# Decoder block, one core per 128 tokens: halo products by output columns, x turned on chip, masks and final gain loaded later, four orders changed

## Chip, cores and metric

One Trainium2 chip, all 8 cores, one launch. The metric is device time in microseconds (us) of the slowest core. Each core computes 128 of the 1024 tokens from start to end; the cores exchange nothing.

## What is computed

```python
h = rms_norm(x, g_mix)
cb, cc, cx, q, k, v, gate_c, gate_a = split(h @ w_in)          # 1024 -> 6656 columns
conv = (cb * causal_depthwise_conv(cc * cx, conv_w)) @ w_conv_out     # 3 taps
q, k = partial_rotary(q), partial_rotary(k)                    # 16 query heads, 4 key heads
attn = sliding_window_sink_attention(q, k, v, sinks) @ w_attn_out     # window 128
x = x + (sigmoid(gate_c) * conv + sigmoid(gate_a) * attn) @ w_o
h = rms_norm(x, g_ffn)
x = x + (silu(h @ w_gate) * (h @ w_up)) @ w_down               # 2816 wide
out = rms_norm(x, g_final)
```

The three taps reach two tokens back, so each core also needs `cc * cx` for the last two tokens of the block before its own: the halo. It needs keys and values of that block too.

## The kernel before, in words

All weights come as one stream of 36 chunks of 2 MB (the last is 1 MB), in the order of `STREAM`: kv, cc0, cx0, q0, q1, cc1, cx1, cb0, cb1, gc0, gc1, ga0, ga1, co0, ao0, co1, ao1, wo0, wo1, then gate, up and down chunks g0, u0, ... d5. SyncE (SP) issues them into six raw slots; a slot is filled again once the chunk in it is multiplied (`chunk_done`). ScalarE (ACT) rounds each half chunk to fp32r (`w_hi`, three slots, so three chunks ahead of TensorE), VectorE (DVE) writes the remainder into the raw slot (`w_lo`), and TensorE (PE) multiplies three times: high by high, low by high, high by low. A chunk is 24 matmuls of 128x512.

Every engine runs one list written out by hand, with a semaphore wait ahead of each step that needs another engine. Pieces of smaller work stand between the chunks, or by `between=` after the first half of one:

- Warm-up: 26 matmuls on zeros while the first data load. They end where the kv matmuls begin.
- `halo_half(name, half)`: the two halo tokens by four of the eight k rows of a cc or cx chunk, in fp32, at four column tiles of the array at once. The four tiles take two output quarters of 256 columns each, for two halves of k. `leave_halo` (ACT) copies each of the four results out with the factor `rstd_halo`, `turn_halo` (PE) adds the two halves of k and turns cc and cx by the table `halo_pick`, and `gate_halo` (DVE) multiplies them into `u_t`.
- `sum_squares`: two matmuls sum the squares for the token norms. A third (with the table `halo_rows`) moves the factor of the last two tokens to where the halo needs it.
- Softmax of four groups of heads g: `score(g)` on PE, `softmax_start(g)` on ACT and DVE, `softmax_exp(g)` on ACT, `softmax_end(g)` on DVE, `turn_probs(g)` on PE, `leave_probs(g)` on ACT, `mask_probs(g)` on DVE, `weigh_values(g)` on PE. Between these DVE makes the `w_lo` of chunks needed some 10 us later (`split_after`).
- FFN: `act_pair` p on DVE (up times silu), turned on PE in the middle of the next chunk (`turn_act`), split by ACT and DVE (`b_hi`, `b_lo`).
- x for the residual is loaded behind the chunk gc0, the final gain behind wo0; both are 512 KB.

Of the kernel before, what the change touches and what calls it, by code (L numbers as in the profile page):

```python
# [18 lines left out]
ALU = mybir.AluOpType  # L19
# [52 lines left out]
WARM_UP = 26  # L72


TURNS = ["k", "q0", "q1", "p0", "u0", "p1", "p2", "u1", "p3", "cb0",
# [10 lines left out]
TABLE = {"keep_cur": P, "take_cur": P, "halo_rows": P, "halo_pick": 2 * HALO_TOKENS, "prev_bias": 1, "rope_cos": 2 * ROT,  # L86
# [10 lines left out]
def block_kernel(nc, x_own_d, xt_own_d, xt_prev_d, w_stream, g_final_d, first_table_d, table_d, out_d):  # L97
    with ExitStack() as ctx:
# [12 lines left out]
        for i in range(RAW_SLOTS):  # L111
# [38 lines left out]
        halo_c = tanh_c[:, 0:N].rearrange("p (w n) -> p w n", w=2)  # L150
# [9 lines left out]
        table = sb("table", [P, sum(TABLE.values())])  # L160
        ident, gain = columns(first_table, FIRST_TABLE)
        keep_cur, take_f, halo_rows, halo_pick, prev_bias, rope_cos, rope_sin, taps, sink = columns(table, TABLE)
# [6 lines left out]
        rms = sb("rms", [P, 4])  # L169
        rstd = sb("rstd", [P, 4])  # L170
        half_rstd = sb("half_rstd", [P, 1])
        rstd_halo = sb("rstd_halo", [P, 1])
        halo_cx = sb("halo_cx", [P, 4, HALO_TOKENS])
# [9 lines left out]
        x_loaded = sem("x_loaded")  # L183
        xt_loaded, xt_prev_loaded = ([sem(f"{n}_loaded{half}") for half in range(2)] for n in ("xt", "xt_prev"))
        first_table_loaded, table_loaded, final_loaded = (
            sem(n) for n in ("first_table_loaded", "table_loaded", "final_loaded"))
# [13 lines left out]
        halo_rstd_done, halo_rstd_ready = sem("halo_rstd_done"), sem("halo_rstd_ready")  # L200
# [11 lines left out]
        halo_turned, halo_cx_ready, halo_u = sem("halo_turned"), sem("halo_cx_ready"), sem("halo_u")  # L212
# [9 lines left out]
        halo_ps = sum_ps[:, N:N + 8 * HALO_TOKENS].rearrange("p (k r) -> p k r", r=HALO_TOKENS)  # L222
# [49 lines left out]
        def _(sp):  # L272
# [72 lines left out]
        def _(pe):  # L345
# [94 lines left out]
            for _ in range(WARM_UP):  # L440
                last = nc.tensor.matmul(sum_ps[:, 0:N], b_hi[:, 0, :], b_hi[:, 0:4, :], start=True, stop=True)  # L441
            last.then_inc(warmed_up, 1)
# [4 lines left out]
            def halo_half(name, half):  # L447

                i = AT[name]
                pe.wait_ge(*part_loaded(i, half))  # L450
                for step in range(2):
                    for j in range(4):
                        rows = slice(HALO_COLS * j, HALO_COLS * (j + 1))
                        k, col = 4 * half + 2 * (j // 2) + step, j % 2 * 2 * P
                        last = nc.tensor.matmul(halo_out[HALO_OF.index(name)][rows, 0:2 * P], halo[:, k, :],  # L455
                                                w_raw[i % RAW_SLOTS][:, k * N + col:k * N + col + 2 * P],
                                                start=(half == 0 and step == 0), stop=(half == 1 and step == 1))
                last.then_inc(halo_done, 1)
# [23 lines left out]
            def sum_squares():  # L482
                pe.wait_ge(ones_ready, 1)
                pe.wait_ge(square_sums, 6)
                for which in range(2):
                    last = nc.tensor.matmul(wide_ps[:, which:which + 1], token_squares[which][:, 0:P], ones[:],
                                            start=True, stop=True)
# [6 lines left out]
            def squares_and_halo():  # L494
                sum_squares()
                halo_half("cx0", 0)
# [23 lines left out]
            def score(g):  # L520
                pe.wait_ge(k_t_ready, 1)
                pe.wait_ge(q_t_ready, g // 2 + 1)
                if g == 0:

                    pe.wait_ge(halo_rstd_ready, 1)
# [19 lines left out]
            def weigh_values(g):  # L545
                pe.wait_ge(pt_cur_ready, g + 1)
                pe.wait_ge(v_ready, 1)
                if g % 2 == 0:

                    pe.wait_ge(*((halo_read, 4) if g == 0 else (halo_u, 2)))  # L550
# [14 lines left out]
            def turn_halo(half):  # L565

                pe.wait_ge(halo_read, 2 * half + 2)
                if half == 0:

                    pe.wait_ge(kv_read, 4)  # L570
                for w in range(2):
                    for j in range(2):
                        last = nc.tensor.matmul(halo_ps[:, w * 4 + 2 * j:w * 4 + 2 * j + 2, :],
                                                halo_c[:, w, j * P:(j + 1) * P], halo_pick, start=True, stop=True)
                last.then_inc(halo_turned, 1)
# [11 lines left out]
            pe.wait_ge(halo_read, 2)  # L587
# [19 lines left out]
            def halo_and_probs():  # L607
                turn_halo(1)
                turn_probs(1, (pt_all_ready, 1))

            own_k8("cb0", between=halo_and_probs)
            score(3)
            weigh_values(0)
            pe.wait_ge(u_ready, 2)
            own_k8("cb1", between=lambda: turn_probs(2, (u_t_ready, 5)))
            weigh_values(1)
# [779 lines left out]
```

## Time and profile before

| | |
|---|---|
| median of 3 runs | 252.19 us (251.76 to 252.72) |
| the profiled execution: its time | 250.87 us |
| its span on the slowest core (core 1) | 249.1 us |
| spans of the 8 cores | 247.8 to 249.1 us |
| PE, DVE, ACT busy | 96%, 85%, 75% |
| mean of the DMA engines' busy share | 9 tenths or more from 6 to 230 us |
| HBM traffic | 76.87 MB read, 311 GB/s over the span |

The profiled execution took 1.32 us less than the median of the timed runs. 1.8 us of its time lie outside the span. PE is busy nearly all the time, but VectorE is too in the softmax stage, and the DMA engines carry the weights without a pause until 230 us, so three resources are close to each other.

### The profile page before, as it was taken

Reading aid. Unit: us, or ns where it says so; the run is one execution under the profiler, and the core shown is the slowest. Engines: PE = TensorE matmul, PEld = TensorE weight load, DVE = VectorE, ACT = ScalarE, POOL = GpSimd, SP = SyncE. Lnnn points to the kernel's source line nnn. Section 1 sums busy time; section 2 is a strip of 40 time slices with the busy share of each in tenths; the row PEclk is TensorE's granted clock in tenths of the full one; section 3 lists DMA queues with packets and bytes.
Section 4 is the critical chain, followed back from the end, with each engine's and each line's share of the span. In section 5 each row is a group of like instructions: output and inputs, shape, how many; then the busy total and the mean of one; then the engine's idle time right before and its main releaser. Section 6 shows DMA issues by size and latency. Waiting matters only on the chain.

```text
span 249.1 us, 3200 instructions; the slowest of 8 cores (247.8 to 249.1 us)
## 1 busy us (share of the span) xinstructions
PE 239.4 (96%) x1198; PEld 188.5 (76%) x1198; DVE 211.7 (85%) x201; ACT 186.1 (75%) x201; POOL 5.9 (2%) x22
## 2 busy tenths in 40 slices
PE   7999999999999999999999999999999989999990
PEld 6886688676786677788888878888888868887770
DVE  3599499638999999999999969999979759878863
ACT  4668797778999699769667749979575676578913
POOL 0000400220000000000000000000000000000000
PEclk9999999999999999999999999999999999999997
DMA  7999999999999999999999999999999999999202
GB/s 163 304 346 322 332 346 328 355 325 335 329 334 332 334 351 333 346 333 317 339 351 330 350 345 334 334 346 341 351 334 343 346 325 347 329 350 310 106 0 84
DMA packets 12974, 77.59 MB, mean 312 GB/s; under 512 B 1440, under 2 KB 1696, under 8 KB 4256
## 3 DMA queue, kind: packets, MB, share of 16 engines
q1 hardware_dynamic: 12672, 77.07, 92.4%
q10 hardware_dynamic: 288, 0.34, 0.4%
q8 instruction: 9, 0.15, 0.2%
q14 instruction: 5, 0.04, 0.1%
HBM read 76.87 MB, written 0.52 MB: 311 GB/s over the span
## 4 chain that ended last, share of the span: by engine, by line
PE 68%; DVE 13%; DMA 11%; issue 4%; ACT 1%; SPq 0%; DVEq 0%; ACTq 0%
PE proj_ps L374 35%; DMA w_raw<-in_w_stream 11%; PE sum_ps L394 8%; PE wide_ps L374 7%; DVE w_lo L981 6%; PE wide_ps L394 4%; PE sum_ps L441 3%; PE turn_ps L432 3%; PE sum_ps L474 1%; PE sum_ps L471 1%; PE sum_ps L476 1%; PE sum_ps L455 1%; DVE row_max L1088 1%; DVE scores L1086 1%; PE sum_ps L554 1%
## 5 line engine op out<-in xcount | busy, mean ns | idle before, releaser
L981 DVE TENSOR_TENSOR w_lo<-w_raw,w_hi 128x2048 fp32r<-128x2048 f32 (+2 forms) x74 | 156.1, 2147 | 17.0 <-ACT w_hi L715 9.9
L715 ACT ACTIVATE w_hi<-w_raw 128x2048 fp32r<-128x2048 f32 (+1 forms) x72 | 130.4, 1847 | 26.7 <-DMA w_raw<-in_w_stream 22.8
L374 PE MATMUL proj_ps<-w_hi,a_hi 128*128 128x512 f32 x160 | 44.9, 402 | 0.0
L374 PE MATMUL proj_ps<-w_hi,a_lo 128*128 128x512 f32 x160 | 43.1, 391 | 0.0
L374 PE MATMUL proj_ps<-w_lo,a_hi 128*128 128x512 f32 x160 | 43.0, 390 | 0.0
L374 PEld LDWEIGHTS proj_ps<-w_hi,a_lo 128*128 128x128 f32 x160 | 30.0, 188 | 6.7 <-DVE a_lo L993 0.2
L374 PEld LDWEIGHTS proj_ps<-w_lo,a_hi 128*128 128x128 f32 x160 | 29.9, 188 | 6.7 <-DVE w_lo L981 0.4
L374 PEld LDWEIGHTS proj_ps<-w_hi,a_hi 128*128 128x128 f32 x160 | 28.6, 188 | 7.3 <-issue 2.4
L394 PE MATMUL sum_ps<-w_hi,b_hi 128*128 128x512 f32 x44 | 17.3, 393 | 0.6 <-issue 0.6
L394 PE MATMUL sum_ps<-w_hi,b_lo 128*128 128x512 f32 x44 | 17.1, 390 | 0.0
L394 PE MATMUL sum_ps<-w_lo,b_hi 128*128 128x512 f32 x44 | 12.2, 389 | 0.0
L374 PE MATMUL wide_ps<-w_hi,a_hi 128*128 128x512 f32 x40 | 11.0, 397 | 0.0
L374 PE MATMUL wide_ps<-w_hi,a_lo 128*128 128x512 f32 x40 | 10.7, 390 | 0.0
L374 PE MATMUL wide_ps<-w_lo,a_hi 128*128 128x512 f32 x40 | 10.7, 389 | 0.0
L394 PEld LDWEIGHTS sum_ps<-w_hi,b_hi 128*128 128x128 f32 x44 | 8.3, 188 | 2.7 <-ACT b_hi L702 1.0
L441 PE MATMUL sum_ps<-b_hi 128*128 128x512 f32 x26 | 8.5, 500 | 1.5 <-DVE b_hi L1006 1.5
L394 PEld LDWEIGHTS sum_ps<-w_lo,b_hi 128*128 128x128 f32 x44 | 8.3, 188 | 1.7
L394 PEld LDWEIGHTS sum_ps<-w_hi,b_lo 128*128 128x128 f32 x44 | 8.3, 188 | 1.7
L441 PEld LDWEIGHTS sum_ps<-b_hi 128*128 128x128 f32 x26 | 6.5, 254 | 3.1 <-DVE b_hi L1006 1.5
L374 PEld LDWEIGHTS wide_ps<-w_hi,a_lo 128*128 128x128 f32 x40 | 7.5, 188 | 1.6
L374 PEld LDWEIGHTS wide_ps<-w_lo,a_hi 128*128 128x128 f32 x40 | 7.5, 188 | 1.6
L702 ACT ACTIVATE b_hi<-turn_ps 128x512 fp32r<-128x512 f32 (+1 forms) x8 | 4.5, 566 | 5.4 <-PE turn_ps L432 5.4
(162 smaller groups left out, 268.1 us busy)
## 6 DMA issues: line engine op xcount, KB each, us to landing
w_raw<-in_w_stream SPq DMA_DIRECT2D x68, 1024.0 KB, 21.3
w_raw<-in_w_stream SPq DMA_DIRECT2D x12, 256.0 KB, 8.2
h_f<-in_xt_own SPq DMA_DIRECT2D x2, 256.0 KB, 3.7
hp_f<-in_xt_prev SPq DMA_DIRECT2D x2, 256.0 KB, 7.4
x<-in_x_own SPq DMA_DIRECT2D x1, 512.0 KB, 29.3
u_t<-in_g_final SPq DMA_DIRECT2D x1, 512.0 KB, 16.8
out_tokens<-x SPq DMA_DIRECT2D x1, 256.0 KB, 2.3
out_tokens<-x ACTq DMA_DIRECT2D x1, 256.0 KB, 2.9
```

Source lines behind the costliest of these rows:

```text
L374: last = nc.tensor.matmul(out, st[:, k, :], weights[meets_low][:, cols(k)], start=(k == 0 and j == 0), stop=(k == KT - 1 and j == len(pass ...
L394: return nc.tensor.matmul(ps[:, cols(n)], st[:, base + k, :], w[:, at:at + N], start=first, stop=final)
L432: last = nc.tensor.transpose(bank[:, j, :], src, ident)
L441: last = nc.tensor.matmul(sum_ps[:, 0:N], b_hi[:, 0, :], b_hi[:, 0:4, :], start=True, stop=True)
L455: last = nc.tensor.matmul(halo_out[HALO_OF.index(name)][rows, 0:2 * P], halo[:, k, :], w_raw[i % RAW_SLOTS][:, k * N + col:k * N + col + 2 ...
L471: nc.tensor.matmul(kv_ps[own], t_hi[:, k, :], hi[:, cols(k)], start=(k == 0), stop=False)
L474: nc.tensor.matmul(kv_ps[own], t_lo[:, k, :], hi[:, cols(k)], start=False, stop=False)
L476: last = nc.tensor.matmul(kv_ps[own], t_hi[:, k, :], lo[:, cols(k)], start=False, stop=(k == KT - 1))
L554: last = nc.tensor.matmul(sum_ps[odd * HEAD:(odd + 1) * HEAD, 2 * g * P:2 * (g + 1) * P], v[:, own, kv_head * HEAD:(kv_head + 1) * HEAD], ...
L702: return nc.scalar.activation(dst, src, ACT.Copy, scale=scale).then_inc(done, 1)
L715: nc.scalar.activation(w_hi[i % HI_SLOTS][:, part], w_raw[i % RAW_SLOTS][:, part], ACT.Copy).then_inc(w_hi_ready, step)
L981: V.tensor_tensor(lo, raw, hi.bitcast(F32), ALU.subtract).then_inc(w_lo_ready, end - first)
```

## The change

- Halo: each column tile takes one output quarter of 128 columns over all of k. There are twice as many matmuls, of half as many columns. cc and cx stand in the same layout, so DVE multiplies them as they come, only the product is turned, and by one matmul for each half, where there were four. cx has no copy on ACT.
- The halo's factor comes out of a third matmul in `sum_squares` over the squares of the last two tokens repeated 64 times. The matmul with `halo_rows` and its copy are gone.
- `x` is not loaded: PE turns the loaded transposed x back in the warm-up (8 transposes), ACT copies it out. 24 warm-up matmuls are left of 26.
- `keep_cur` and `take_cur` are loaded as `masks` behind cc1; the table in front is 56.5 KB where it was 246.5 KB; the final gain is loaded behind the last weights.
- Orders: `turn_probs(1)` and `(2)` stand behind `score(3)` and `weigh_values(1)`, `turn_halo(1)` in the middle of cb1; the low half of gu5 is made behind `act_pair` 4; ACT's second half of q0's split stands behind the halo copy; the byte mask is made later on DVE.

```diff
-WARM_UP = 26
+WARM_UP = 24
-                if i == AT["gc0"]:
-                    sp.dma_start(x[:], x_own_d).then_inc(x_loaded, 16)
-                if i == AT["wo0"]:
-
-                    sp.wait_ge(tap_step, 2 * (TAPS - 1))
-                    sp.dma_start(g_final, g_final_d).then_inc(final_loaded, 16)
+                if i == AT["cc1"]:
+                    sp.dma_start(masks[:], masks_d).then_inc(masks_loaded, 16)
+            sp.wait_ge(tap_step, 2 * (TAPS - 1))
+            sp.dma_start(g_final, g_final_d).then_inc(final_loaded, 16)
...
+            for n in range(WARM_UP):
                 last = nc.tensor.matmul(sum_ps[:, 0:N], b_hi[:, 0, :], b_hi[:, 0:4, :], start=True, stop=True)
+                if n == 6:
+                    turn_tokens(0)
+                if n == 16:
+                    turn_tokens(1)
...
+                for k in range(4 * half, 4 * half + 4):
                     for j in range(4):
...
+                        last = nc.tensor.matmul(halo_out[HALO_OF.index(name)][HALO_COLS * j:HALO_COLS * (j + 1), 0:P],
+                                                halo[:, k, :], w_raw[i % RAW_SLOTS][:, k * N + j * P:k * N + (j + 1) * P],
+                                                start=(k == 0), stop=(k == KT - 1))
...
+                pe.wait_ge(square_sums, 7)
+                last = nc.tensor.matmul(wide_ps[:, 2:3], token_squares[1][:, P:2 * P], ones[:], start=True, stop=True)
...
-            pe.wait_ge(table_loaded, 16)
-            pe.wait_ge(rstd_ready, 1)
-            nc.tensor.matmul(wide_ps[:, 2:3], halo_rows, rstd[:, 1:2], start=True, stop=True).then_inc(halo_rstd_done, 1)
...
+                nc.tensor.matmul(halo_ps, halo_u_f, halo_pick, start=True, stop=True).then_inc(halo_turned, 1)
...
+                V.scalar_tensor_tensor(halo_u_f, halo_out[2 * half + 1][:, 0:P], rstd_halo, halo_c, ALU.mult, ALU.mult
+                                       ).then_inc(halo_gated, 1)
...
                     else:
                         split_low(AT[f"gu{PAIRS - 1}"], 0, 4)
-                        split_low(AT[f"gu{PAIRS - 1}"], 4, 8)
...
                 if p == PAIRS - 2:
+                    split_low(AT[f"gu{PAIRS - 1}"], 4, 8)
                     split_low(AT[f"d{PAIRS - 3}"], 0, 4)
```

PE in the softmax stage, before, from the turn of the first probabilities on (`silu_pair` holds the keys and `hp_f` the queries of `score`, `turn_ps<-...scores` is `turn_probs`, `sum_ps<-table,tanh_c` is `turn_halo`, `sum_ps<-pt_all,v` and `pt_cur,v` are `weigh_values`, `proj_ps` rows are chunks):

```order
L432 MATMUL turn_ps1<-first_table,scores0 128x128 x4
...
L573 MATMUL sum_ps<-table,tanh_c 128x4 x4
L432 MATMUL turn_ps1<-first_table,scores1 128x128 x4
...
L534 MATMUL wide_ps<-silu_pair,hp_f 128x256 x4
L554 MATMUL sum_ps<-pt_all0,v 64x256 x2
...
L432 MATMUL turn_ps0<-first_table,scores0 128x128 x4
...
L554 MATMUL sum_ps<-pt_all1,v 64x256 x2
```

The same stretch now:

```order
L431 MATMUL turn_ps1<-first_table,scores0 128x128 x4
...
L540 MATMUL wide_ps<-silu_pair,hp_f 128x256 x4
L431 MATMUL turn_ps1<-first_table,scores1 128x128 x4
L560 MATMUL sum_ps<-pt_all0,v 64x256 x2
...
L579 MATMUL sum_ps<-table,tanh_c 128x8
...
L560 MATMUL sum_ps<-pt_all1,v 64x256 x2
L560 MATMUL sum_ps<-pt_cur1,v 64x256 x2
L431 MATMUL turn_ps0<-first_table,scores0 128x128 x4
```

The turns of the second and third probabilities come later on PE, each at a chunk's end, and the halo's turn is one matmul.

DVE near the end, before, around the fifth activation pair (`act_pair`; slots 2 and 3 of `w_lo` are gu5 and d3):

```order
L981 TENSOR_TENSOR w_lo2_51<-w_raw2,w_hi2 128x2048 x2
L1249 SCALAR_TENSOR_TENSOR act_pair<-proj_ps1,rstd,silu_pair 128x512
L981 TENSOR_TENSOR w_lo3_52<-w_raw3,w_hi0 128x2048
L993 TENSOR_TENSOR b_lo<-turn_ps1,b_hi 128x512
```

And now:

```order
L984 TENSOR_TENSOR w_lo2_51<-w_raw2,w_hi2 128x2048
L1264 SCALAR_TENSOR_TENSOR act_pair<-proj_ps1,rstd,silu_pair 128x512
L984 TENSOR_TENSOR w_lo2_51<-w_raw2,w_hi2 128x2048
L984 TENSOR_TENSOR w_lo3_52<-w_raw3,w_hi0 128x2048
L996 TENSOR_TENSOR b_lo<-turn_ps1,b_hi 128x512
```

One of the two halves of gu5 moved from ahead of the pair to behind it.

## Rows read from the trace of the kernel before

**Rows 1.** The page, its first line and its line of busy times.

```profile
span 249.1 us, 3200 instructions; the slowest of 8 cores (247.8 to 249.1 us)
PE 239.4 (96%) x1198; PEld 188.5 (76%) x1198; DVE 211.7 (85%) x201; ACT 186.1 (75%) x201; POOL 5.9 (2%) x22
```

**Rows 2.** Timeline of PE, core 1: waits in brackets.

```profile
82.46 0.66 PE L432 MATMUL turn_ps<-first_table,scores 128*128 128x128 f32 x4 [0.35 <-DVE scores L1104]
...
93.25 0.65 PE L554 MATMUL sum_ps<-pt_all,v 128*64 128x256 f32 x4 [0.28 <-DVE pt_cur L1112]
...
205.15 0.47 PE L394 MATMUL sum_ps<-w_hi,b_hi 128*128 128x512 f32 x1 [0.63 <-issue]
...
225.10 0.66 PE L432 MATMUL turn_ps<-first_table,act_pair 128*128 128x128 f32 x4 [0.17 <-DVE act_pair L1249]
...
231.57 0.44 PE L432 MATMUL turn_ps<-first_table,act_pair 128*128 128x128 f32 x2 [0.34 <-DVE act_pair L1249]
```

**Rows 3.** Chain of work that ended last: start, us, what (softmax stage).

```profile
56.81 2.29 DVE w_lo L981
...
92.51 0.70 DVE pt_cur L1112
```

**Rows 4.** Busy time by stretch, core 1: PE, PEld, DVE, ACT, POOL, clock, DMA, GB/s.

```profile
60.00:94.00 34.00, 33.28 (x188) 24.67 (x180) 33.24 (x54) 31.80 (x68) 0.00 (x0) 1.00 1.00 335
```

**Rows 5.** Timeline of ACT, core 1, before the third down chunk.

```profile
201.34 1.92 ACT L715 ACTIVATE w_hi<-w_raw 128x2048 fp32r<-128x2048 f32 x1 [1.75 <-DMA w_raw<-in_w_stream]
203.17 0.67 ACT L933 ACTIVATE silu_pair<-wide_ps,rstd 128x512 f32<-128x512 f32 x1
```

**Rows 6.** Chain of work, small pieces on PE: start, us, line, records.

```profile
21.00 1.86 PE wide_ps L455 x32
...
25.81 0.34 PE wide_ps L486 x4
26.15 1.00 PE turn_ps L455 x16
...
31.11 0.31 PE wide_ps L503 x2
...
34.36 0.44 PE turn_ps L432 x4
...
40.27 0.79 PE sum_ps L573 x8
```

**Rows 7.** Chain of work, the warm-up.

```profile
1.49 8.51 PE sum_ps L441 x26
```

**Rows 8.** Busy time from 4 to 8 us: core 0, then core 5.

```profile
4.00:8.00 4.00, 4.00 (x16) 3.18 (x16) 1.54 (x3) 1.99 (x3) 0.00 (x0) 1.00 0.93 252
...
4.00:8.00 4.00, 4.00 (x11) 3.10 (x11) 1.69 (x3) 1.98 (x3) 0.00 (x0) 1.00 0.98 217
```

**Rows 9.** Small DVE instructions: count, ns min/median/max, first and last start, forms.

```profile
L1076 DVE COPY halo_cx<-sum_ps x2: 157/158/160, 45.0 to 81.0; 128x8 f32<-128x8 f32 x2
...
L1078 DVE TENSOR_TENSOR u_t<-sum_ps,halo_cx x2: 167/168/168, 45.2 to 81.2; 128x8 f32<-128x8 f32 x2
...
L1068 DVE SCALAR_TENSOR_TENSOR u<-proj_ps,rstd,u x2: 741/742/744, 42.2 to 73.5; 128x512 f32<-128x512 f32 x2
```

**Rows 10.** DMA issues: KB each, median us from issue to landing.

```profile
w_raw<-in_w_stream SPq DMA_DIRECT2D x68, 1024.0 KB, 21.3
...
x<-in_x_own SPq DMA_DIRECT2D x1, 512.0 KB, 29.3
u_t<-in_g_final SPq DMA_DIRECT2D x1, 512.0 KB, 16.8
...
table<-in_table SPq DMA_DIRECT2D x1, 246.5 KB, 13.5
```

**Rows 11.** Timeline of DVE, core 1, around the fifth activation pair.

```profile
219.89 4.49 DVE L981 TENSOR_TENSOR w_lo<-w_raw,w_hi 128x2048 fp32r<-128x2048 f32 x2 [1.18 <-ACT w_hi L715]
224.30 0.74 DVE L1249 SCALAR_TENSOR_TENSOR act_pair<-proj_ps,rstd,silu_pair 128x512 f32<-128x512 f32 x1
```

**Rows 12.** Core 4: its span and clock; GpSimd and PE around the queries' turn.

```profile
core 4: 249.0 us, clock 0.999
...
47.88 2.36 POOL L325 TENSOR_TENSOR pt_cur<-q,table 128x64 f32<-128x64 f32 x1
...
52.84 0.63 PE L432 MATMUL turn_ps<-first_table,q 128*128 128x128 f32 x4 [1.54 <-POOL q L328]
```

More of the change, by code:

```diff
@@ L160, in block_kernel @@
         table = sb("table", [P, sum(TABLE.values())])
+        masks = sb("masks", [P, sum(MASKS.values())])
         ident, gain = columns(first_table, FIRST_TABLE)
-        keep_cur, take_f, halo_rows, halo_pick, prev_bias, rope_cos, rope_sin, taps, sink = columns(table, TABLE)
+        keep_cur, take_f = columns(masks, MASKS)
+        halo_pick, prev_bias, rope_cos, rope_sin, taps, sink = columns(table, TABLE)
         rope_cos, rope_sin = (t.rearrange("p (w r) -> p w r", w=2) for t in (rope_cos, rope_sin))
@@ L439, in _, with turn_tokens @@
             pe.wait_ge(setup_done, 2)
-            for _ in range(WARM_UP):
+            def turn_tokens(half):
+                pe.wait_ge(xt_loaded[half], 16)
+                pe.wait_ge(first_table_loaded, 16)
+                turn(f"x_{half}", [h_f[:, 4 * half + j, :] for j in range(4)])
+            for n in range(WARM_UP):
                 last = nc.tensor.matmul(sum_ps[:, 0:N], b_hi[:, 0, :], b_hi[:, 0:4, :], start=True, stop=True)
+                if n == 6:
+                    turn_tokens(0)
+                if n == 16:
+                    turn_tokens(1)
             last.then_inc(warmed_up, 1)
@@ L485, in sum_squares @@
                 for which in range(2):
-                    last = nc.tensor.matmul(wide_ps[:, which:which + 1], token_squares[which][:, 0:P], ones[:],
-                                            start=True, stop=True)
+                    nc.tensor.matmul(wide_ps[:, which:which + 1], token_squares[which][:, 0:P], ones[:],
+                                     start=True, stop=True)
+                pe.wait_ge(square_sums, 7)
+                last = nc.tensor.matmul(wide_ps[:, 2:3], token_squares[1][:, P:2 * P], ones[:], start=True, stop=True)
                 last.then_inc(mean_ready, 1)
@@ L565, in turn_halo @@
             def turn_halo(half):
-                pe.wait_ge(halo_read, 2 * half + 2)
+                pe.wait_ge(halo_gated, half + 1)
                 if half == 0:
+                    pe.wait_ge(table_loaded, 16)
                     pe.wait_ge(kv_read, 4)
[L571 to L575, printed above, removed]
+                nc.tensor.matmul(halo_ps, halo_u_f, halo_pick, start=True, stop=True).then_inc(halo_turned, 1)
             pe.wait_ge(cc_read, 1)
@@ L750, in _, with leave_tokens @@
             split_x(1)
+            def leave_tokens(half):
+                act.wait_ge(turned, TURN[f"x_{half}"])
+                copy(x[:, cols(half)], turn_ps[half][:].rearrange("p k t -> p (k t)"), x_ready)
+            leave_tokens(0)
             for row in range(1, 4):
@@ L756, in _ @@
             split_prev(1)
+            leave_tokens(1)
             split_h(0)
@@ L960, in _ @@
             act.wait_ge(rms_ready, 5)
-            nc.scalar.activation(rms[:, 3:4], ssq[:, 4:5], ACT.Sqrt, scale=1.0 / D, bias=first_mean[:]
+            nc.scalar.activation(rms[:, 4:5], ssq[:, 4:5], ACT.Sqrt, scale=1.0 / D, bias=first_mean[:]
                                  ).then_inc(rms_ready, 1)
@@ L1392 @@
     out = nc.dram_tensor("out_tokens", (P, D), F32, kind="ExternalOutput").ap()
-    block_kernel(nc, *(aps["in_" + n] for n in ("x_own", "xt_own", "xt_prev", "w_stream", "g_final", "first_table", "table")), out)
+    block_kernel(nc, *(aps["in_" + n] for n in ("xt_own", "xt_prev", "w_stream", "g_final", "first_table", "table", "masks")), out)
     r = run_bass_kernel_spmd(nc, in_maps, core_ids=list(range(CORES)))
```

143 lines of the change are left out of this document (68 added, 75 removed).

## Prediction

> **What bounds the kernel now.** I read the page first. PE is busy for 239.4 of 249.1 us and DVE for 211.7 [rows 1], so PE looks like the bound. That busy share does not say what PE's position hangs on, so I went to the waits on its timeline. There are five that are not part of a normal change between kinds of matmul [rows 2]: 0.35 us for softmax's scaled scores, 0.28 us for the masked probabilities, and then, 110 us later, 0.63, 0.17 and 0.34 us in the FFN. The two early ones have one cause: the chain of work that ended last leaves PE at 56.81 us and runs through DVE until 92.51 + 0.70 = 93.21 us [rows 3]. Over 60 to 94 us DVE is busy 33.24 us of 34 [rows 4]. So PE's position at 93.25 us is DVE's, and work taken from PE between 57 and 93 us comes back as a longer wait at 93.25. The 0.63 us is a DMA matter: ACT sat 1.75 us until a weight half landed, and only then did the silu and the split behind it on its list [rows 5], for which PE's down chunk waited. The last two waits end with an activation pair on DVE [rows 2].
>
> **The change, part by part**, for core 1, in us at PE's place in the program.
>
> Warm-up. 26 matmuls take 8.51 [rows 7], 0.33 each over both clocks, so two fewer give 0.65. Four 128-column turns take 0.44 [rows 6] at the full clock. The first four stand before the clock has risen: core 0 starts 16 matmuls from 4 to 8 us, core 5 only 11, 0.36 each [rows 8], so the seven matmuls ahead of the turns end at 1.5 + 7 x 0.36 = 4.0 us or later, on a slow clock on most cores. At half the clock the turns cost 0.88, the second four 0.44. Sum +0.67. Nothing hides it, since kv follows at once. I take +0.6.
>
> Halo products. A chunk's two halves are 32 records in 1.86, one half alone is 16 in 1.00 [rows 6], so four groups of four column tiles take 0.86, or 0.215 a group. Now a half has eight groups of half the columns. Lower bound: columns alone set the pace, 0.108 a group, no cost. Upper: the pace is by the instruction, 0.215 a group, then 8 halves get 32 groups more, +6.9. The nearest row is a turn: it loads 128 weight columns (four tiles of 32 are as many) and moves 128 columns in 0.11 [rows 6]. That is 64 groups by 0.11 against 32 by 0.215, +0.15, which I take.
>
> A rule speaks against this part. The Trainium skill, "TensorE: Matmul & The Clock Gate", section "Wait — 56ns, not 53.3ns?", says that start-to-start does not drop below about 25 ns however few columns, and that with hardware decode off the sequencer needs some 62 ns for each matmul. A record now takes 0.215/4 = 54 ns [rows 6], under 62, so the trace disagrees with the second bound for this kernel. By that bound 128 records more would cost 7.9 us. The new 27 ns would lie just above the first bound, which leaves the sum as it is.
>
> Third squares matmul: four records took 0.34 [rows 6], so +0.17. The `halo_rows` matmul goes, -0.31 [rows 6], but cx0 then waits for its low part from DVE, whose chain begins at the squares; I give it nothing, with 0.3 as the other bound. The halo's turn: four matmuls were 0.79 [rows 6], one is about 0.2, so -0.6 ahead of 56.8 us and -0.6 behind it. The front sums to +0.6 + 0.15 + 0.17 - 0.6 = +0.3 at 56.8 us.
>
> DVE from 57 to 93 us. A copy and a product of 8 columns leave, 0.16 and 0.17 [rows 9]. A 128-column product out of PSUM comes, between 0.16 and the 0.74 of the 512-column one [rows 9]; by columns 0.16 + (0.74 - 0.16) x 120/504 = 0.30. A small copy, 0.16 or 0.1 when pipelined, comes ahead of the last softmax group. Net +0.1. The second halo turn (-0.6) and the turn that waited 0.35 are on PE while DVE is the chain: no gain, PE waits longer at `weigh_values(2)`, some 1 to 2 us. PE is at 93.25 + 0.3 + 0.1 = 93.65. ACT loses a copy here and gets none; it had waited in this stretch. The byte mask moves to where DVE waits for the halo of cc1, free if the masks have landed, and 128 KB directly behind cc1 should have.
>
> DMA. 1 MB takes 3.1 at 335 GB/s [rows 4]. The queue is some 21 us deep at all times [rows 10], so what leaves it pulls all that follows ahead: x 512 KB, 1.57; the final gain 512 KB, 1.57 (moved behind the weights, wanted after the last matmul, so it has time); tables 246.5 KB against 56.5 + 128 KB, 0.2. The FFN's weights land 3.3 earlier. ACT's waits of 1.75 there end, and with them the 0.63 wait on PE and the late start that made the 0.34 one. The pair of the fifth gate starts after 4.49 of low parts [rows 11]; one half, 2.25, now stands behind it, so the 0.17 goes. DVE then has that half later, but it also no longer waits 1.18 for ACT [rows 11]. The three waits are 1.14; I take -1.0, as the last pair stays close on DVE's list.
>
> Core 1: +0.4 - 1.0 = -0.6. The slowest core decides, and core 4 has 249.0 without DMA waits in the tail; it lost 1.54 on PE to GpSimd's 2.36 us instruction beside DVE's split [rows 12]. The queries' copy there comes about 0.55 earlier (190 KB less ahead), which makes this rarer, and without it core 4 has room. So the profiled execution goes from 250.87 (span 249.1) to about 250.2.
>
> The timed runs had a median of 252.19, 1.32 above the profiled time. PE's own work is the same in both, so I read part of the 1.32 as weights landing later, which the new slack of 3.3 covers. I add 0.1 for it in the likeliest case: 252.19 - 0.7 - 0.1 = **251.4**, own range 250.9 to 251.9.
>
> **Rivals.**
>
> (a) The weight stream sets the end of the timed runs. For it: three waits of the profile already come from it, and its slack is nil. Against: most of the kernel shows none. Then 3.3 us of DMA come in until PE's order binds, the 0.6 and most of the 1.32: 252.19 - 0.6 - 1.2 = 250.4.
>
> (b) The change does not do what it says: the tail is held by DVE and by the pairs, and the early weights only fill slots. For it: both last waits are on DVE's pairs [rows 2]. Then +0.4 stays and 0.2 comes back: 252.4.
>
> (c) Slower: the halo's column tiles are paid by the instruction. For it: 0.215 a group is also what two weight loads and matmuls of any small size might need. Against: the turn's 0.11. Full price 252.19 - 0.8 + 6.8 = 258.2. It decides from 0.14 a group on: 64 groups by 0.033 more is 2.1, which takes the gain of 0.8 and adds 1.3.
>
> (d) The clock rises later, since turns stand where matmuls kept PE busy. The spread of cores, 16 against 11 matmuls in the same 4 us [rows 8], prices it: five matmuls of 0.23 are 1.2 us. Against: cores with 11 are not the slowest. It gives 252.5. Beside it: the Trainium skill, the same page, "Part 4: PE-mode transpose", states that a transpose does not count as PE-busy for the clock in the way a matmul does; no row here has one ahead of the rise.
>
> (e) GpSimd's queries meet the byte mask and DVE's split on every core, as on core 4 [rows 12]: the 1.54 for all, of which core 4 already shows the effect: 252.19 + 0.9 = 253.1.
>
> **How the numbers follow.** Chances: my forecast 0.43, (a) 0.31, (b) 0.11, (c) 0.05, (d) 0.06, (e) 0.04. What a measurement of this kernel tells from no change is about 0.5%, 1.26 us: below 250.93 is faster, above 253.45 slower. Faster takes nearly all of (a) and a tenth of the forecast's, with what it may have beyond its range: 0.36. Slower takes (c), half of (e), some of (d), and what I have not seen: 0.11. The rest is 0.53. The range reaches from (a), with its own lower side, to (e)'s edge: 249.9 to 252.9, and leaves out (c), half of (e) and little of (a) and (b).
>
> **What would show it.** Halo groups 0.11 apart in the new trace, not 0.215; kv's first matmul 0.4 to 0.7 later than before; the halo's turn at 0.2; PE's wait at `weigh_values(2)` grown to 1 us or more, and its start at 93.4 to 93.9; ACT without waits for weights after 150 us and no wait on PE for the third down chunk; the fifth pair ahead of PE. I am wrong if PE is earlier than before at 93 us, which would mean that DVE's chain was not the bound, or if ACT still waits for weights in the FFN.

## The result, and the profile after

| | before | changed |
|---|---|---|
| median of the timed runs | 252.19 us | 250.57 us (249.66 to 251.32) |
| ratio, 95% interval | 1 | 0.9949 (0.9927 to 0.9970) |
| profiled execution, its slowest core | 250.87, 249.1 us | 250.47, 248.7 us |
| mean span of the eight cores there | 248.5 us | 247.9 us |

The changed kernel is 1.6 us faster by the medians (0.64%) and 0.51% by the ratio, which is just at what a measurement of this kernel tells from no change. Measured again the ratio was 0.9967 (0.9937 to 0.9997). In some executions the cores of one die run at a lower clock and take some per cent longer; these are left out of every ratio and mean below. The page now reads:

```profile
span 248.7 us, 3446 instructions; the slowest of 8 cores (246.8 to 248.7 us)
PE 238.7 (96%) x1320; PEld 190.9 (77%) x1320; DVE 211.8 (85%) x202; ACT 184.9 (74%) x200; POOL 5.9 (2%) x22
```

Beside [rows 1] only the weight loads (PEld) have moved by more than 1.2 us, from 188.5 to 190.9, in 122 more records. So the places that the prediction named come next. The chain of work that ended last (start, us, what, records), with what answers to [rows 6] and [rows 7]:

```profile
1.49 3.35 PE sum_ps L445 x7
...
4.95 1.08 PE turn_ps L431 x4
6.03 2.88 PE sum_ps L445 x10
8.92 0.44 PE turn_ps L431 x4
9.35 1.62 PE sum_ps L445 x7
...
21.98 1.89 PE wide_ps L461 x64
...
27.14 0.22 PE wide_ps L495 x2
27.36 1.01 PE turn_ps L461 x32
```

The halo's records have doubled and their time has not: 64 in 1.89 where 32 took 1.86. Between one half and both lie (1.89 - 1.01)/8 = 0.11 us a group, 27 ns a record. The first four turns of x stand where the warm-up's matmuls are still 0.43 us apart and took 1.08; the second four, where they are 0.23 apart, took 0.44. On this core kv's first matmul starts at 10.81, 0.43 later than before; over the eight cores the mean went from 9.78 to 9.96.

The timeline of PE, core 5, with waits in brackets, beside [rows 2]:

```profile
77.06 1.13 PE L540 MATMUL wide_ps<-silu_pair,hp_f 64*128 64x256 f32 x8 [0.36 <-DVE scores L1096]
...
82.62 0.28 PE L579 MATMUL sum_ps<-table,tanh_c 128*128 128x8 f32 x2
...
95.04 0.65 PE L560 MATMUL sum_ps<-pt_all,v 128*64 128x256 f32 x4 [1.75 <-DVE pt_cur L1122]
...
225.70 0.60 PE L431 MATMUL turn_ps<-first_table,act_pair 128*128 128x128 f32 x4
...
231.63 0.39 PE L431 MATMUL turn_ps<-first_table,act_pair 128*128 128x128 f32 x2
```

The wait at `weigh_values(2)` has grown from 0.28 to 1.75, and is this long on all eight cores. A new one of 0.36 stands at `score(3)`; six cores have it. In the FFN the waits are gone, on every core. The halo's turn, the third row, takes 0.14 from its start to the next matmul's, where it took 0.81 (on core 1, 40.10 to 40.91). VectorE, core 5, where it is the chain and around the fifth pair [rows 11]:

```profile
88.89 4.48 DVE L984 TENSOR_TENSOR w_lo<-w_raw,w_hi 128x2048 fp32r<-128x2048 f32 x2
...
94.30 0.68 DVE L1122 TENSOR_TENSOR pt_cur<-pt_all,masks 128x512 f32<-128x512 f32 x1
...
220.81 2.29 DVE L984 TENSOR_TENSOR w_lo<-w_raw,w_hi 128x2048 fp32r<-128x2048 f32 x1 [1.18 <-ACT w_hi L717]
223.18 0.75 DVE L1264 SCALAR_TENSOR_TENSOR act_pair<-proj_ps,rstd,silu_pair 128x512 f32<-128x512 f32 x1
```

One low half, not two, now stands ahead of the pair's product. In the list of waits of the same core VectorE waits for something new, the masks, some 47 us into the kernel:

```profile
DVE take_cur L1143 <- DMA masks<-in_masks: 2.6, 1, 2.6
```

It waits there on every core, 1.56 to 2.60 us. In the kernel before it waited at this place for TensorE (2.32 on core 1), and behind it VectorE again waits over 4 us for TensorE on cores 0, 1, 5 and 7, so that no delay of TensorE is seen from it. The DMA queue (KB each, median us from issue to landing), and ACT on core 5 in the FFN:

```profile
w_raw<-in_w_stream SPq DMA_DIRECT2D x68, 1024.0 KB, 18.5
```

```profile
205.14 1.92 ACT L717 ACTIVATE w_hi<-w_raw 128x2048 fp32r<-128x2048 f32 x1 [1.23 <-DMA w_raw<-in_w_stream]
```

The queue has lost 2.8 us of its depth [rows 10], and the last weights land 2.5 us earlier (mean of the cores, 234.0 to 231.5). ACT still waits for weights, but TensorE no longer waits for ACT.

**Where the time came from.** I cut every core's trace at four of TensorE's landmarks. Median over the cores of each stretch, in us (co0 and wo0 are the first products of those chunks):

| | kv's start | kv to cc0 | cc0 to co0 | co0 to wo0 | wo0 to the last matmul | to the end |
|---|---|---|---|---|---|---|
| before | 9.76 | 12.96 | 90.7 | 22.25 | 105.72 | 6.3 |
| changed | 9.84 | 12.98 | 91.1 | 22.25 | 105.32 | 6.1 |
| changed, second profile | 10.16 | 12.98 | 90.5 | 22.25 | 105.28 | 6.5 |

Only one stretch has changed for good, the one behind wo0: 0.4 us on every core. On three cores of the kernel before it was longer, 107.7, 107.1 and 106.9; in the changed kernel no core is above 105.4. A bracket of the timeline is smaller than what a wait costs: between the starts of matmuls, core 1 lost 0.79, 0.33 and 0.50 us where [rows 2] have 0.63, 0.17 and 0.34, since ends of matmuls are modelled.

Means over the cores add up, where medians hide what strikes a few. The last matmul starts at 242.2 before and at 241.7 and 241.4 in the two profiles of the changed kernel. The stretch behind wo0 alone went from 106.3 to 105.3: 0.4 on all cores and 0.6 from the three late ones. In the first profile the start and the middle gave 0.5 of this back.

### The profile page after: what moved, and what is told of

Its sections match the earlier page's. It is cut to its first block, busy times and chain, and to the rows that moved or that the text cites. A ratio compares the mean times of both kernels' runs of the same rounds, so it can differ in the third digit from the quotient of the medians.

```text
span 248.7 us, 3446 instructions; the slowest of 8 cores (246.8 to 248.7 us)
## 1 busy us (share of the span) xinstructions
PE 238.7 (96%) x1320; PEld 190.9 (77%) x1320; DVE 211.8 (85%) x202; ACT 184.9 (74%) x200; POOL 5.9 (2%) x22
## 4 chain that ended last, share of the span: by engine, by line
PE 71%; DVE 13%; DMA 11%; issue 2%; ACT 2%; DVEq 0%; ACTq 0%
PE proj_ps L373 31%; PE sum_ps L393 12%; PE wide_ps L373 11%; DMA w_raw<-in_w_stream 11%; DVE w_lo L984 6%; PE wide_ps L393 4%; PE sum_ps L445 3%; PE turn_ps L431 3%; PE sum_ps L480 1%; PE sum_ps L477 1%; PE sum_ps L482 1%; DVE scores L1096 1%; DVE row_max L1098 1%; PE sum_ps L560 1%; DVE pt_cur L1122 1%
## 5 line engine op out<-in xcount | busy, mean ns | idle before, releaser
L996 DVE TENSOR_TENSOR b_lo<-turn_ps,b_hi 128x512 fp32r<-128x512 f32 (+1 forms) x8 | 5.2, 654 | 5.8 <-ACT b_hi L704 5.8
```

Of the source, the lines that this page charges most:

```text
L996: V.tensor_tensor(dst, whole, hi.bitcast(F32), ALU.subtract).then_inc(split_lo, 1)
```

## Experiments

Each kernel was timed in five rounds beside the kernel before. As the slowest of eight cores scatters by over 1 us from run to run, the table has the mean span of all eight cores too, which scatters by 0.2 to 0.6; over the 7 to 12 runs of a kernel this leaves some 0.1, and 0.2 for the two kernels of chip C with late weights. Both are means over runs, so the ratios beside them differ a little. A, B and C are three chips. "Tail" is the stretch from wo0 to the last matmul, in the profile of each. In the columns of times and spans the second number is the kernel before's on the same chip.

| kernel | chip | ratio, 95% interval | time, before | mean span, before | tail: median, cores over 105.9 |
|---|---|---|---|---|---|
| changed, again | A | 0.9967 (0.9937 to 0.9997) | 251.1, 251.8 | 248.0, 248.5 | 105.3, 0 |
| x by DMA | A | 0.9962 (0.9942 to 0.9983) | 250.9, 251.8 | 247.9, 248.5 | 105.3, 2 |
| x twice | A | 0.9952 (0.9933 to 0.9972) | 250.7, 251.8 | 247.9, 248.5 | 105.3, 1 |
| gain early | A | 0.9957 (0.9935 to 0.9980) | 250.9, 251.8 | 248.0, 248.5 | 105.3, 1 |
| half of taps later | B | 0.9939 (0.9908 to 0.9971) | 250.8, 252.2 | 247.9, 248.9 | 105.3, 0 |
| turns back | B | 0.9939 (0.9912 to 0.9966) | 250.8, 252.2 | 248.1, 248.9 | 105.3, 0 |
| tail order back | B | 0.9985 (0.9951 to 1.0018) | 252.0, 252.2 | 248.7, 248.9 | 105.7, 0 |
| 20 warm-up matmuls | B | 0.9944 (0.9915 to 0.9973) | 250.8, 252.2 | 247.9, 248.9 | 105.3, 0 |
| before, tail order alone | C | 0.9958 (0.9920 to 0.9997) | 252.1, 252.8 | 248.8, 249.2 | 107.0, 5 |
| taps last | C | 0.9911 (0.9874 to 0.9948) | 250.8, 252.8 | 247.9, 249.2 | 105.3, 0 |
| taps last, old DMA | C | 1.0036 (0.9993 to 1.0079) | 253.7, 252.8 | 249.4, 249.2 | 106.1, 6 |
| taps last, 20 warm-up | C | 0.9914 (0.9877 to 0.9950) | 250.9, 252.8 | 247.9, 249.2 | 105.3, 0 |

**The changed kernel again.** No edit.

> The changed kernel itself once more, beside the three that follow, so that each is compared on one chip. Every theory expects 250.6 us (250.3 to 250.9), 1.6 us under the kernel before.

0.5 us slower than expected in the mean, and 0.7 under the kernel before, not 1.6. The effect of the change lies between the two measurements, as far as these tell.

**Which bytes matter: x by DMA, x twice, gain early.**

```diff
 x by DMA
-WARM_UP = 24
+WARM_UP = 26
...
-TURNS = ["x_0", "x_1", "k", ...
+TURNS = ["k", ...
...
+                if i == AT["gc0"]:
+                    sp.dma_start(x[:], x_own_d).then_inc(x_ready, 16)
...
-                    turn_tokens(0)
-                    turn_tokens(1)
...
-            leave_tokens(0)
...
-            leave_tokens(1)
...
 x twice
+                if i == AT["cx1"] + RAW_SLOTS:
+                    sp.dma_start(square_out, x_own_d).then_inc(spare_loaded, 16)
...
+            act.wait_ge(spare_loaded, 16)
 gain early
+                if i == AT["wo0"]:
+                    sp.wait_ge(tap_step, 2 * (TAPS - 1))
+                    sp.dma_start(g_final, g_final_d).then_inc(final_loaded, 16)
-            sp.wait_ge(tap_step, 2 * (TAPS - 1))
-            sp.dma_start(g_final, g_final_d).then_inc(final_loaded, 16)
```

> The changed kernel, with x (512 KB) loaded by DMA behind gc0 again, no turns of x in the warm-up, and 26 warm-up matmuls. Theory A (the weight stream holds the end of the FFN): kv starts 0.4 us earlier, but every FFN weight lands about 1.5 us later and 0.5 to 0.9 us of waits come back behind 200 us, so 250.7 to 251.3. Theory B (the tail was freed by the order of work on VectorE and the bytes don't matter): only the 0.4 us of the warm-up is left, 250.2 and no wait of TensorE behind 200 us.

> The changed kernel, with x turned on chip as before and 512 KB more loaded into a buffer that nobody reads, behind the weights of ga1: it doubles the suspected cost and touches nothing else. Theory A: weights of the FFN land 1.5 us later, waits of 0.5 to 1.0 us behind 200 us, 251.1 to 251.6. Theory B: 250.6, no waits.

> The changed kernel, with the final gain's DMA (512 KB) back behind wo0, ahead of the FFN's weights; no byte more or less in all. Theory A: as in the kernel with the double load, weights behind wo0 land 1.5 us later, 251.1 to 251.6. Theory B: 250.6. A third (the end of the run waits for the gain itself, which is last in the stream): 250.6 or less, since the gain then lands long ahead of its use.

All four kernels of chip A are within 0.1 us in their mean span. The last two, 250.7 and 250.9, are below theory A's 251.1 to 251.6. The first, 250.9, lies in theory A's range, but so does the changed kernel itself on this chip, 251.1, and theory B's 250.2 was not reached either; the times do not decide. The traces do in part: 512 KB more in front of the FFN's weights, 1.57 us of stream, is covered by slack on most cores, and 4 of the 24 had a longer tail. The worst of them, core 2 with x by DMA, shows what it is when the slack is gone. ACT waited 1.13 us for a weight half at 227.5, and the pair came late:

```profile
232.23 0.44 PE L433 MATMUL turn_ps<-first_table,act_pair 128*128 128x128 f32 x2 [1.58 <-DVE act_pair L1259]
```

x by DMA also prices the warm-up, but one profile does not do: on this chip kv started at 9.96 in its mean of the cores, at 10.22, 10.19 and 9.86 in the three kernels that turn x. Over all eight profiles here with 24 warm-up matmuls and the turns kv starts at 10.1 (9.9 to 10.3), over the four with 26 and no turns at 9.7 (9.6 to 10.0), so the turns of x cost some 0.4 us net of two matmuls.

**Is VectorE's chain the bound of the middle: half of the taps later.**

```diff
             mask_probs(1)
-            add_taps(0)
             softmax_start(3)
...
             mask_probs(2)
+            add_taps(0)
             split_after("cb1")
```

> The changed kernel, with the first half of the convolution's taps (8 operations of 0.29 us, 2.3 us on VectorE) moved from ahead of softmax_start(3) to behind mask_probs(2). Theory A (VectorE's chain from 57 to 95 us is what TensorE waits for at weigh_values(2)): the wait of 1.75 us there falls under 0.6, and the end comes 1.0 to 1.4 us earlier, 249.2 to 249.6. Theory B (the weight stream takes it back): the wait at 95 us is gone, but as much waiting shows for weights behind 200 us, 250.3 to 250.6. Theory C (the wait only moves on to the taps' readers, the turns of cb or the low halves of gc0): wait of over 1 us between 95 and 110 us, 250.4.

The wait left `weigh_values(2)`, and stood at `weigh_values(3)`, nearly as long (1.57 to 1.67 on the eight cores); core 1:

```profile
100.87 0.65 PE L560 MATMUL sum_ps<-pt_all,v 128*64 128x256 f32 x4 [1.66 <-DVE pt_cur L1122]
```

So it was theory C, at a place that I had not named. Nothing measurable was gained: 247.9 as its neighbours.

**The moved turns: turns back.**

```diff
-            own_k8("cb0")
-            score(3)
-            turn_probs(1, (pt_all_ready, 1))
+            own_k8("cb0", between=halo_and_probs)
+            score(3)
             weigh_values(0)
...
-            own_k8("cb1", between=lambda: turn_halo(1))
+            own_k8("cb1", between=lambda: turn_probs(2, (u_t_ready, 5)))
             weigh_values(1)
-            turn_probs(2, (u_t_ready, 5))
...
```

The copies and the halo's product that belong to these turns went back on ScalarE and VectorE too.

> The changed kernel, with the turns of probs 1 and 2 and the halo's second turn at their old places (inside cb0, inside cb1), and what reads them on ScalarE and VectorE too. Theory A (VectorE's chain decides the middle): the wait at weigh_values(2) stays within 0.4 us of 1.75 and so does the time, 250.4 to 250.8. Theory B (the mended order brought what was gained): waits of TensorE for turned probs' copies, in all 0.5 us or more, 251.1 or over.

The long wait fell apart into four; core 7:

```profile
74.01 0.39 PE L579 MATMUL sum_ps<-table,tanh_c 128*128 128x8 f32 x2 [0.83 <-DVE tanh_c L1085]
75.02 0.66 PE L431 MATMUL turn_ps<-first_table,scores 128*128 128x128 f32 x4 [0.62 <-DVE scores L1116]
...
83.61 0.66 PE L431 MATMUL turn_ps<-first_table,scores 128*128 128x128 f32 x4 [0.16 <-DVE scores L1116]
...
94.39 0.65 PE L560 MATMUL sum_ps<-pt_all,v 128*64 128x256 f32 x4 [0.30 <-DVE pt_cur L1124]
```

They sum to 1.9, and all end with VectorE. Not every core has all four; with the waits at `score` counted in, TensorE waits 1.7 us between 60 and 100 us in the mean of the cores, where the two profiles of the changed kernel have 2.2 and 1.9. The wait at `weigh_values(2)` did not stay as I had expected, but the time did (+0.2 in the mean span against its neighbours, hardly outside the noise). Where TensorE meets the chain is a matter of order; what it waits in all changed little.

**The tail's order: tail order back, and before with the tail order alone.**

```diff
                     else:
                         split_low(AT[f"gu{PAIRS - 1}"], 0, 4)
+                        split_low(AT[f"gu{PAIRS - 1}"], 4, 8)
...
                 if p == PAIRS - 2:
-                    split_low(AT[f"gu{PAIRS - 1}"], 4, 8)
                     split_low(AT[f"d{PAIRS - 3}"], 0, 4)
```

> The changed kernel, with the second low half of the last gate and up chunk split ahead of the fourth pair again. Theory A (weights' landing freed the tail): a wait of 0.2 to 0.35 us for the pair's turn at most comes back, 250.6 to 250.9. Theory B (this order freed the tail): the waits of 0.6 to 1.1 us behind 200 us come back, 251.3 to 251.7.

> The kernel before, with one line moved: the second low half of the last gate and up chunk is split behind the fourth pair's product, as in the changed kernel. Nothing else of the change. Theory T (this order gives the gain; the rest of the change gives nothing that lasts): wait of 0.33 us at 225 us gone on every core, stretch from the first product of wo0 to the last matmul 105.3 us in place of 105.7, mean span of the cores 0.4 to 0.6 us under the kernel before, time 0.5 to 1.5 us under it. Theory D (fewer and later bytes of DMA matter as much): waits for weights of 0.6 to 1.8 us behind 200 us stay on two or three cores, and the time is at most 0.5 us under the kernel before.

The first has this edit on the changed kernel, the second its reverse on the kernel before. With the order back, TensorE on core 5 waits for the fifth pair, whose product on VectorE stands behind two halves (PE first, then DVE):

```profile
224.45 0.66 PE L431 MATMUL turn_ps<-first_table,act_pair 128*128 128x128 f32 x4 [0.17 <-DVE act_pair L1265]
```

```profile
219.24 4.49 DVE L984 TENSOR_TENSOR w_lo<-w_raw,w_hi 128x2048 fp32r<-128x2048 f32 x2 [1.18 <-ACT w_hi L717]
223.65 0.74 DVE L1265 SCALAR_TENSOR_TENSOR act_pair<-proj_ps,rstd,silu_pair 128x512 f32<-128x512 f32 x1
```

All eight cores have this wait and a tail of 105.65 to 105.71. The time came out higher than I had expected of either theory: 252.0, nearly the kernel before, while its three neighbours on the chip have 250.8. In mean span it costs 0.6 to 0.8 against them. The profile shows 0.4 of this; the rest I can't place.

Alone on the kernel before, the order took the wait at 225 us away on every core, and gave 0.4 us of mean span and 0.7 of time, as theory T has it (with a noise of 0.2 on the 0.4). But theory D's waits for weights stayed, on more cores than it had said: there weights come late on most cores; core 5, PE, then ACT, then DVE:

```profile
206.52 0.47 PE L394 MATMUL sum_ps<-w_hi,b_hi 128*128 128x512 f32 x1 [1.33 <-ACT b_hi L702]
...
233.03 0.44 PE L432 MATMUL turn_ps<-first_table,act_pair 128*128 128x128 f32 x2 [0.82 <-DVE act_pair L1248]
```

```profile
202.72 1.92 ACT L715 ACTIVATE w_hi<-w_raw 128x2048 fp32r<-128x2048 f32 x1 [1.26 <-DMA w_raw<-in_w_stream]
204.54 0.67 ACT L933 ACTIVATE silu_pair<-wide_ps,rstd 128x512 f32<-128x512 f32 x1
...
228.27 1.92 ACT L715 ACTIVATE w_hi<-w_raw 128x2048 fp32r<-128x2048 f32 x1 [0.89 <-DMA w_raw<-in_w_stream]
```

```profile
230.29 2.29 DVE L981 TENSOR_TENSOR w_lo<-w_raw,w_hi 128x2048 fp32r<-128x2048 f32 x1 [0.67 <-ACT w_hi L715]
232.50 0.48 DVE L1248 SCALAR_TENSOR_TENSOR act_pair<-wide_ps,rstd,silu_pair 128x256 f32<-128x256 f32 x1
```

A late half holds ACT; the silu or the split behind it on ACT's list is late; VectorE's product after that; TensorE last. This is the chain that [rows 5] showed. Five cores had tails of 106.9 to 109.0.

The two parts of the change do not add up one by one. The order without the rest gave 0.4 of mean span, the rest without the order 0.1 (248.7 against 248.9 on chip B, within the noise), and both together 0.5 on chip A and 0.8 to 1.0 in the three neighbours on chip B.

**The front: 20 warm-up matmuls.** `WARM_UP = 24` became `WARM_UP = 20`.

> The changed kernel with 20 warm-up matmuls in place of 24, the turns of x at the same places. Theory A (kv starts when the warm-up ends, its data is there): kv's first matmul 0.6 to 0.9 us earlier, 249.7 to 250.1. Theory B (the data isn't there): kv starts at the same time and the wait shows ahead of it, 250.6. Theory C (the front's gain is given back where VectorE is the bound, at 95 us, whose wait grows by it): 250.4 to 250.6 with kv earlier.

kv started at 9.49 in the mean, some 0.5 to 0.7 earlier than in the changed kernel's two profiles, and the end came no earlier than on its neighbours (247.9). This looks like theory C, but its sign is missing: the wait at `weigh_values(2)` is 1.72 to 1.76, no longer than before, and it ends earlier, at 93.5 in the mean of the cores against 94.2 and 93.7. The chain on VectorE started earlier with TensorE. The gain even reached the last matmul, which starts at 241.0 in the mean, against 241.7 and 241.4. It was lost behind it. From there to the end it took 6.8 in the mean, against 6.1 and 6.5, and most of the difference is in the two stores of the result. The changed kernel's page, then this one's (KB, us from issue to landing):

```profile
out_tokens<-x ACTq DMA_DIRECT2D x1, 256.0 KB, 2.5
```

```profile
out_tokens<-x ACTq DMA_DIRECT2D x1, 256.0 KB, 3.2
```

Over the cores this store took 2.5 and 2.9 us in the two profiles of the changed kernel and 3.2 here. Why is not shown; the last matmuls of the eight cores lie within 1.0 us here and within 1.9 in both profiles of the changed kernel, so the stores may get into each other's way, but no run tests it.

**The whole chain: taps last, and on top of it the old DMA order or the short warm-up.**

```diff
-            add_taps(0)
             softmax_start(3)
...
             split_after("cb1")
-            add_taps(1)
             mask_probs(3)
+            add_taps(0)
+            add_taps(1)
             split_after("gc0")
```

The second of the three adds to it both edits of x by DMA and gain early, the third `WARM_UP = 20`.

> The changed kernel, with both halves of the convolution's taps (16 operations, 4.6 us on VectorE) moved behind mask_probs(3). Since the wait of 1.8 us only went on from weigh_values(2) to weigh_values(3) with one half moved, and what is split behind it has 3.6 us or more of slack, theory A (VectorE's work ahead of mask_probs(3) is what TensorE waits for) expects no wait of over 0.3 us between 88 and 110 us, the stretch from cc0 to co0 at 88.3 to 89.3 in place of 90.1 to 91.1, mean span 246.2 to 246.8, time 248.6 to 249.4. Theory B (the weight stream takes it back): waits of 1 us or more for weights behind 200 us on most cores, mean span 247.3 or over. Theory C (the wait moves on once more, to the turned cb, the low halves or the conv's product co0): 1 us or more ahead of 125 us, mean span 247.5 to 248.0.

> The kernel with both halves of the taps moved, and on top of it the DMA order of the kernel before: x by DMA behind gc0 (no turns in the warm-up, 26 warm-up matmuls), the final gain behind wo0. 1.0 MB, or 3.1 us of the stream, is then ahead of the FFN's last weights. Theory A (bytes matter once TensorE is ahead of VectorE): waits for weights behind 200 us of 0.8 to 2.5 us on half of the cores or more, time 1 us or more above the kernel with the taps moved alone. Theory B (the stream has room even so): the two within 0.4 us.

> The kernel with both halves of the taps moved, with 20 warm-up matmuls in place of 24. Theory A (nothing waits between kv and co0 now but the softmax chain): the 0.4 to 0.5 us by which kv starts earlier arrive at the end, mean span 245.8 to 246.4, 0.4 under the kernel with 24. Theory B (they are swallowed by a wait ahead of 100 us, or by the weight stream): within 0.15 of it.

With both halves out of the way TensorE ran through both weightings without a wait, and the stretch from cc0 to co0 fell to 88.3 to 88.9 on five cores. Then it stopped once more, in the next stretch, whose median grew from 22.25 to 23.73; PE, then DVE, core 1:

```profile
99.12 0.65 PE L560 MATMUL sum_ps<-pt_all,v 128*64 128x256 f32 x4
```

```profile
119.18 1.20 PE L373 MATMUL proj_ps<-w_hi,a_lo 128*128 128x512 f32 x4 [1.12 <-DVE a_lo L996]
```

```profile
111.84 6.69 DVE L984 TENSOR_TENSOR w_lo<-w_raw,w_hi 128x2048 fp32r<-128x2048 f32 x3
118.44 1.28 DVE L996 TENSOR_TENSOR a_lo<-sum_ps,a_hi 128x512 fp32r<-128x512 f32 x2
```

The busy time by stretch of the same core (us, then busy PE, PEld, DVE, ACT, POOL, clock, DMA, GB/s) shows why:

```profile
58.00:100.00 42.00, 42.00 (x250) 31.54 (x248) 41.20 (x65) 39.53 (x75) 0.00 (x0) 1.00 1.00 338
100.00:120.00 20.00, 18.88 (x86) 15.26 (x85) 19.91 (x17) 16.89 (x14) 0.00 (x0) 1.00 1.01 342
```

VectorE is busy 61.1 of the 62 us from 58 to 120. I had worked out the slack of the weights' low halves (3.6 us) but not that of the attention's own low part, behind three of them. That is theory C: of the 1.8 us, 0.3 to 0.9 are left at wo0 by the medians, and nothing that the mean span shows. This is the fastest version of the study, 0.9911 of the kernel before; beside the changed kernel itself, 0.9949 and 0.9967, the intervals overlap, so it is not shown to be faster than that. Twenty warm-up matmuls add nothing to it: kv starts at 8.8, but the stretch to cc0 grows from 12.98 to 13.94, so what that stretch needs was not there in time (theory B).

The old DMA order on top of it costs 2.9 us of time and 1.4 of mean span: theory A. Core 5, its ACT first:

```profile
203.51 1.92 ACT L715 ACTIVATE w_hi<-w_raw 128x2048 fp32r<-128x2048 f32 x1 [1.26 <-DMA w_raw<-in_w_stream]
```

```profile
207.31 0.77 PE L396 MATMUL sum_ps<-w_hi,b_hi 128*128 128x512 f32 x1 [2.31 <-ACT b_hi L702]
```

Counting cores with a tail over 105.9 us: with 1 MB more ahead of the FFN's last weights 14 of 24 (the kernel before, with the tail order, with the taps last); with 0.5 MB more 4 of 24; with none 0 of 64. In the last of the three with 1 MB, no core is at the 105.3 of its neighbours: the eight have 105.5 to 109.4. So most cores have slack for 0.5 MB and few for 1 MB; this is not a price per byte.

## Why the prediction was right, and where not

The time lay in the range. The first measurement is just below 250.93, on the faster side (0.36), the second within 0.5% (0.53). The value 251.4 was 0.8 us too high for the first median, and 0.5 by its ratio (0.9949 of 252.19 is 250.9). The second measurement's 251.1 belongs to 251.8 for the kernel before; by its ratio, 251.4, it is what I had put.

*VectorE's chain decides the middle.* Right in its kind. The wait at `weigh_values(2)` came out at 1.75 us on all cores, where I had 1 to 2. `weigh_values(2)` starts at 94.2 and 93.7 in the mean of the cores of the two profiles against 93.7 before, for which I had 0.4 later. Part of this fit is luck: at `score(1)`, near 61 us, TensorE was not 0.3 later but 0.2 to 0.4 earlier (61.4 and 61.2 against 61.6), and from there to `weigh_values(2)` it took 0.7 and 0.4 longer, where I had put VectorE's added work at 0.1. Two errors of opposite sign met. Three experiments took work or waits away from this stretch, and each time the wait came back at another place, at last at 119 us. What I missed is the new wait at `score(3)`, one step ahead on the same chain. I had also put the masks as landed when VectorE wants them; it waited for them on every core, with no loss that the traces show.

*Halo by column tiles.* Right: 0.11 us a group, +0.03 in 64 records. Rival (c) is gone. The third squares matmul took 0.22 for two records, and the halo's turn 0.14, where I had 0.17 and 0.2.

*Warm-up, +0.6.* Too large: some 0.4 over all profiles. The first four turns did take twice and more of the second four, 1.08 against 0.44. But the matmuls came closer together no later than before, so the 2.5 matmuls that the first turns push back, and the two left out, count 0.23 us each: 2.5 x 0.23 + 0.44 - 2 x 0.23 = 0.56. The rest the runs don't explain. And it cost nothing measurable in the end, as the short warm-up shows.

*The clock, rival (d).* The rise came no later: the warm-up's matmuls first stand 0.23 us apart at 5.3 to 7.6 us before, at 5.3 to 7.4 and 5.6 to 7.5 in the two profiles after. But the clock did cost time, at a place that I had not thought of; see below.

*DMA.* The weights land 2.5 us earlier, not 3.3, and two of my signs were wrong. I had said that ACT would not wait for weights after 150 us, and that I would be wrong if it did. It does, 1.23 us at 205 us, and it doesn't matter, because TensorE is covered. The sign to look at is TensorE's wait, or slack, not ACT's.

*The tail, -1.0 on core 1.* A mis-sized term. Core 1's stretch fell from 107.1 to 105.3, by 1.8. I had summed the brackets of [rows 2], 1.14 in all; by starts of matmuls these waits are 1.62. I also took 0.17 for the pair's order, where 0.4 was to be had, and on all eight cores, not on one. With this order put back the mean span loses 0.6 to 0.8, nearly all of the gain.

*From the profile to the timed runs, -0.1.* This is the step that failed for the time of the first measurement. One profiled execution of the kernel before had three cores waiting for weights. The timed median is the slowest of eight cores, and each run has another set of them. Removing waits that strike some cores in some runs should give more there than in one profile. The mean span fell by 0.5 us and the time by 0.7 to 1.6, which fits, but no run shows that this is the reason. Rival (a), 250.4, was built on that, and lies as near to the results as the forecast. It was too plain in its cause: with late weights taken away, the order of the tail was still worth as much or more. So rival (b), for which VectorE's pairs hold the tail, had half of the cause too, but not its sign, since the order that it overlooked was part of the change. Rival (e), GpSimd's queries, did not come. TensorE waits 1.4 us or more for them on 5 of the 96 cores in the twelve traces with the small table in front, and on 4 of 16 in the two with the old one (one core before, three with the tail order alone). That is as I had put it, rarer, and it is a share of the gain that no run isolates.

*What stays open.* Why the tail's order costs 0.6 to 0.8 in mean span and 1.2 in time when the traces show 0.4. How much of the changed kernel's own gain is due to the DMA order: half of the bytes back made no difference, and both halves back were only run with the taps moved. Whether that kernel is slower than the one before is not shown either (1.0036, 0.9993 to 1.0079). And what the stores of the result wait for at the end.

## What to carry to other kernels

Follow the engine that has no gap, not the wait: a wait that moves with every new order, and nearly keeps its size, belongs to an engine that is full all the way (VectorE from 58 to 120 us here). Putting its work elsewhere only moved the wait, from 93 to 101 and to 119 us; less work on that engine should help, which no run here tried. A transfer ahead of needed ones costs nothing while there is slack, so ask how many cores have how much of it, not how many bytes are moved. When a result is the slowest of eight cores, compare the mean span too; it told 0.5 us where the time scattered by more than 1. And follow a gain to the very end: that of the short warm-up was there at the last matmul and gone at the last store.

## What was unexpected of the hardware

TensorE's clock fell in the middle of the kernel. After the wait of 1.8 to 1.9 us at `weigh_values(2)`, core 0 of the changed kernel's second profile (columns as above):

```profile
91.00:93.50 2.50, 0.74 (x6) 0.28 (x4) 2.43 (x6) 2.50 (x5) 0.00 (x0) 1.00 1.02 357
93.50:95.50 2.00, 2.00 (x15) 1.47 (x16) 2.00 (x1) 2.00 (x2) 0.00 (x0) 0.86 0.96 328
95.50:97.00 1.50, 1.50 (x6) 1.30 (x5) 1.50 (x2) 1.50 (x3) 0.00 (x0) 0.50 1.03 366
97.00:98.50 1.50, 1.50 (x5) 1.13 (x5) 1.50 (x4) 1.50 (x2) 0.00 (x0) 0.54 0.95 317
98.50:101.00 2.50, 2.50 (x13) 2.06 (x12) 2.43 (x8) 1.46 (x1) 0.00 (x0) 1.00 1.01 334
```

The granted clock was 0.50, 1.2 GHz, for 3.4 us from 95.0 on, though TensorE had been busy again since 93.5. From `weigh_values(2)` to `weigh_values(3)` that core took 9.1 us where the others took 7.5, so the fall cost 1.6, and the core was the slowest of the eight. Of 56 cores in the seven kernels with a wait of 1.8 to 1.9 us at this place, five had it, 1.1 to 1.5 us after work had resumed; of the 16 with the wait of 0.45 (the kernel before and its variant), none. Four more falls stand at other places of other kernels, with waits of 1.0 to 2.5 us at or just ahead of them; but cores with waits of 1.6 to 2.1 us and no fall are many more. In the timed runs such a fall shows where a core's mean clock is 0.989 or less (this finds five of the nine above). In the second measurement of the changed kernel three of the eight runs had such a core; it was the slowest each time, and these runs took 251.7 in the mean, the five others 250.7. As the slowest core counts, a longer wait that is free on its engine's account is not quite free.
